# Two transformer blocks on one core: the last product as seven block products instead of eight

**Profiler page.** One profiled execution on the slowest core, in us unless ns is written; L12 is line 12 of the kernel. 1 busy time (PEld: TensorE's weight loads), 2 busy tenths in 40 slices (PEclk: granted clock), 3 DMA queues, 4 the chain that ended last, 5 costly groups with the idle time before them and its releaser, 6 DMA issues.

```text
span 1583.9 us, 19578 instructions
## 1 busy us (share of the span) xinstructions
PE 1571.2 (99%) x7591; PEld 1297.3 (82%) x7591; DVE 773.7 (49%) x1111; ACT 503.1 (32%) x750; POOL 709.4 (45%) x273
## 2 busy tenths in 40 slices
PE   9999999999999999999999999999999999999998
PEld 6887788888888988888888887886788988888886
DVE  5901589910165566666103489987673331023203
ACT  3012211210024443443224335237643432124312
POOL 5875189678771344545433002421142244344451
PEclk9999999999999999999999999999999999999999
DMA  6242032232324233332233131331134122223221
GB/s 226 80 133 80 1 111 82 80 122 91 106 98 116 80 107 93 92 106 88 98 106 115 56 106 57 103 80 28 28 107 133 54 91 95 106 83 104 106 89 71
DMA packets 123286, 147.00 MB, mean 93 GB/s; under 512 B 5144, under 2 KB 98376, under 8 KB 123209
## 3 DMA queue, kind: packets, MB, share of 16 engines
q1 hardware_dynamic: 121334, 141.05, 27.8%
q10 hardware_dynamic: 1874, 4.85, 1.0%
HBM read 143.79 MB, written 2.10 MB: 92 GB/s over the span
## 4 chain that ended last, share of the span: by engine, by line
PE 94%; POOL 2%; issue 1%; ACT 1%; DVE 1%; DMA 1%; DVEq 0%; SPq 0%; POOLq 0%; ACTq 0%
PE ps L669 29%; PE ps L670 29%; PE ps L671 29%; PE ps L824 3%; PE ps L899 2%; PE ps L1066 1%; POOL w_lo L622 1%; PE ps L887 1%; PE ps L1083 1%; POOL w_hi L617 1%; PE ps L958 1%; PE ps L920 0%; DMA raw<-in_w_up 0%; POOL spare_lo_out L622 0%; ACT probs_b L1420 0%
## 5 line engine op out<-in xcount | busy, mean ns | idle before, releaser
L622 POOL TENSOR_TENSOR w_lo<-raw,w_hi 128x1024 fp32r<-128x1024 f32 x224 | 558.3, 2513 | 707.6 <-ACT w_hi L1131 704.8
L669 PE MATMUL ps<-hT_hi,w_hi 128*128 128x512 f32 (+1 forms) x928 | 356.2, 384 | 0.8 <-POOL w_lo L622 0.5
L670 PE MATMUL ps<-hT_lo,w_hi 128*128 128x512 f32 (+1 forms) x928 | 354.8, 382 | 0.0
L671 PE MATMUL ps<-hT_hi,w_lo 128*128 128x512 f32 (+1 forms) x928 | 354.8, 382 | 0.0
L1131 ACT ACTIVATE w_hi<-raw 128x2048 fp32r<-128x2048 f32 (+1 forms) x87 | 165.0, 1896 | 241.3 <-PE ps L669 210.8
L669 PEld LDWEIGHTS ps<-hT_hi,w_hi 128*128 128x128 f32 x928 | 174.7, 188 | 37.2 <-issue 2.3
L671 PEld LDWEIGHTS ps<-hT_hi,w_lo 128*128 128x128 f32 x928 | 174.7, 188 | 33.9
L670 PEld LDWEIGHTS ps<-hT_lo,w_hi 128*128 128x128 f32 x928 | 174.8, 188 | 33.3
L617 POOL TENSOR_TENSOR w_hi<-raw,cells 128x2048 fp32r<-128x2048 f32 x35 | 129.6, 3703 | 126.3 <-PE ps L669 125.2
L671 PE MATMUL ps<-w_hi,f_lo 128*128 128x512 f32 x400 | 155.6, 389 | 0.0
L669 PE MATMUL ps<-w_hi,f_hi 128*128 128x512 f32 x400 | 155.6, 389 | 0.0
(11 more groups left out here) (316 smaller groups left out, 2185.7 us busy)
## 6 DMA issues: line engine op xcount, KB each, us to landing
raw<-in_w_in SPq DMA_DIRECT2D x86, 512.0 KB, 4.6
raw<-in_w_up SPq DMA_DIRECT2D x76, 512.0 KB, 4.6
raw<-in_w_down SPq DMA_DIRECT2D x54, 512.0 KB, 4.2
raw<-in_w_out SPq DMA_DIRECT2D x16, 512.0 KB, 4.3
raw<-in_w_ret_o SPq DMA_DIRECT2D x8, 512.0 KB, 4.1
raw<-in_w_sgu_o SPq DMA_DIRECT2D x8, 512.0 KB, 4.0
x<-in_x SPq DMA_DIRECT2D x4, 512.0 KB, 6.1
raw<-in_w_branch_b SPq DMA_DIRECT2D x4, 512.0 KB, 6.0
```

The source lines that it names most:

```text
L622: nc.gpsimd.tensor_tensor(lo[:, c], raw[:, s, c], hi[:, c].bitcast(f32), ALU.subtract).then_inc(unit_split, 1)
L669: first = nc.tensor.matmul(dst, a_hi, b_hi, start=start, stop=False)
L670: nc.tensor.matmul(dst, a_hi, b_lo, start=False, stop=False)
L671: return first, nc.tensor.matmul(dst, a_lo, b_hi, start=False, stop=stop)
```

**Old kernel.**

- median of 3 runs: 1584.16 us (1584.1 to 1584.23)
- the profiled execution, span: 1583.9 us
- TensorE matmuls busy: 1571.2 us, 99% of the span, 7591 of them
- VectorE, ScalarE, GpSimd busy: 773.7, 503.1, 709.4 us
- chain that ended last: TensorE 94%

**Reference program.**

```python
h2 = rmsnorm(x, mlp_norm_w[l])
u = jax.nn.relu(jnp.einsum('bld,df->blf', h2, w_up[l]))
x = x + jnp.einsum('blf,fd->bld', u * u, w_down[l])
...
return rmsnorm(x, final_norm_w)
```

**Modification.** w_down_2 is taken in four blocks q of 1024 rows. In each, the hidden rows are four blocks A (256 tokens by 512) and the weights four blocks B (512 by 512). Strassen's scheme in Winograd's form gives their product as seven block products instead of eight, of sums S of A blocks and sums T of B blocks, each with its own high and low parts; products of one chain accumulate in the same PSUM banks and are added to `x` after each. A product has 24 matmuls. Block q of w_down_2 comes after w_up_2 of q + 1, so units of w_up_2 stand between the blocks, save the last two. VectorE makes the sums, the low parts of the tokens and one weight low per block; GpSimd makes the other six. High parts are given two units ahead, in three slots.

```diff
+PRODUCTS = ("A11 B11", "A12 B21", "S1 T1", "S2 T2", "S4 B22", "S3 T3", "A22 T4")
+LOADS = ("B11", "B21", "B12", "B22")
+CHAIN = {0: "a", 1: "b", 2: "c", 3: "a", 4: "c", 5: "a", 6: "a"}
...
+TO_X = ((0, 0), (0, 0), (2, 1), (0, 1), (0, 1), (2, 1), (2, 0))
+VECTOR_LOW = 2
...
+    out = up[0][2:] + up[1]
+    for q in range(2, FF2_Q):
+        out += down[q - 2] + up[q]
+    return out + down[FF2_Q - 2] + down[FF2_Q - 1]
...
+RAW_SLOTS, W_SLOTS, A_SLOTS = 5, 3, 3
...
+HELD = {"B11": "B11", "B21": "B21", "B12": "B12", "B22": "B22", "T1": "B11", "T2": "B11", "T3": "B12", "T4": "B21"}
+ADDS = ("T1", "T2", "T3", "T4")
+TOKEN_SUMS = ("S3", "S1", "S2", "S4")
...
+            for v in range(len(STREAM)):
+                if low_count(v)[0]:
+                    continue
+                hi, lo = tail_slot(v)
+                pool.wait_ge(tail_hi, v + 1)
+                nc.gpsimd.tensor_tensor(lo[:, 0:UNIT // 2], tail_raw_of(v)[:, 0:UNIT // 2],
+                                        hi[:, 0:UNIT // 2].bitcast(f32), ALU.subtract)
+                nc.gpsimd.tensor_tensor(lo[:, UNIT // 2:UNIT], tail_raw_of(v)[:, UNIT // 2:UNIT],
+                                        hi[:, UNIT // 2:UNIT].bitcast(f32), ALU.subtract).then_inc(tail_low[0], 1)
...
-                for j in range(2 if half == 0 else 0, 8):
-                    unit_T(u + j, t + 2 * j, KT, 256, hT_hi, hT_lo)
-                long(f"down2_{half}", 8, f2_hi, f2_lo,
-                     ready=lambda k, half=half: pe.wait_ge(f2_made, 16 * half + k + 1))
...
+            def down2_product(v, q, n):
+                hi, lo = [w.rearrange("p (k n) -> p k n", k=4) for w in tail_slot(v)]
+                s = (7 * q + n) % A_SLOTS
+                await_low(pe, v)
+                pe.wait_ge(a_lo_made, 7 * q + n + 1)
+                for t in range(2):
+                    dst = claim_tail(2 * v + t)
+                    tok = slice(t * P, (t + 1) * P)
+                    for kk in range(4):
+                        first, last = three(dst, a_hi[:, s, kk, tok], a_lo[:, s, kk, tok], hi[:, kk, :], lo[:, kk, :],
+                                            n in OPENS and kk == 0, kk == 3, n not in OPENS)
+                        if t == 0 and kk == 0:
+                            first.then_inc(tail_started, 1)
+                    last.then_inc(tail_ready, 1)
...
+            def tail_high(v):
+                kind, q, j = STREAM[v]
+                if kind == "up":
+                    await_loaded(act, kind, q, j)
+                else:
+                    w = PRODUCTS[j].split()[1]
+                    if w[0] == "B":
+                        await_loaded(act, kind, q, w)
+                    else:
+                        act.wait_ge(weights_added, 4 * q + ADDS.index(w) + 1)
+                if v < 2:
+                    act.wait_ge(unit_started, U0["up2"] + 1)
+                else:
+                    act.wait_ge(tail_started, v - 1)
+                nc.scalar.activation(tail_slot(v)[0], tail_raw_of(v), ACT.Copy).then_inc(tail_hi, 1)
+            def token_high(v):
+                kind, q, n = STREAM[v]
+                a_n = 7 * q + n
+                name = PRODUCTS[n].split()[0]
+                if name[0] == "A":
+                    act.wait_ge(squared, 8 * q + 8)
+                else:
+                    act.wait_ge(tokens_added, 4 * q + TOKEN_SUMS.index(name) + 1)
+                if a_n >= A_SLOTS:
+                    before = START[(a_n - A_SLOTS) // 7] + (a_n - A_SLOTS) % 7
+                    act.wait_ge(tail_started, before + 2)
+                else:
+                    act.wait_ge(tail_started, 1)
+                nc.scalar.activation(a_hi[:, a_n % A_SLOTS, :, :], tokens_of(q, name), ACT.Copy).then_inc(a_hi_made, 1)
...
+            for at_v in range(N):
+                if at_v:
+                    square(at_v - 1, 1)
+                if at_v + 2 < N:
+                    tail_high(at_v + 2)
+                    if STREAM[at_v + 2][0] == "down":
+                        token_high(at_v + 2)
+                square(at_v, 0)
...
-                        await_psum(dve, t, i)
-                        if j:
-                            dve.wait_ge(f2_made, i * 8 + (16 * half + j))
-                        V.tensor_scalar(f2_t[:, j % 4, :], bank(t), 0.0, None, ALU.max).then_inc(evacuated[BANK[t]], 1)
-                        dve.wait_ge(f2_hi_made, i * 8 + (16 * half + j + 1))
-                        at_ = bass.ds(i * 8 + j, 1)
-                        V.tensor_tensor(f2_lo[:, at_, :], f2_t[:, j % 4:j % 4 + 1, :], f2_hi[:, at_, :].bitcast(f32),
-                                        ALU.subtract).then_inc(f2_made, 1)
...
+                    first, half = TO_X[j]
+                    row = x[:, first + k, half * S:half * S + S]
+                    dve.wait_ge(tail_taken, e)
+                    dve.wait_ge(tail_ready, e + 1)
+                    V.tensor_tensor(row, ps[:, TAIL_BANK[e], :], row, ALU.add).then_inc(tail_taken, 1)
...
+            def weight_sum(q, name):
+                out = raw_part(q, name)
+                if name == "T1":
+                    await_loaded(dve, "down", q, "B11")
+                    await_loaded(dve, "down", q, "B12")
+                    await_low(dve, START[q])
+                    made = V.tensor_tensor(out, raw_part(q, "B12"), out, ALU.subtract)
+                elif name == "T2":
+                    await_loaded(dve, "down", q, "B22")
+                    await_low(dve, START[q] + 2)
+                    made = V.tensor_tensor(out, raw_part(q, "B22"), out, ALU.subtract)
+                elif name == "T3":
+                    await_loaded(dve, "down", q, "B22")
+                    dve.wait_ge(weights_added, 4 * q + 1)
+                    made = V.tensor_tensor(out, raw_part(q, "B22"), out, ALU.subtract)
+                else:
+                    await_low(dve, START[q] + 1)
+                    dve.wait_ge(weights_added, 4 * q + 2)
+                    made = V.tensor_tensor(out, out, raw_part(q, "T2"), ALU.subtract)
+                made.then_inc(weights_added, 1)
+            def token_sum(q, name):
+                out = tokens_of(q, name)
+                if name == "S3":
+                    dve.wait_ge(squared, 8 * q + 8)
+                    if q:
+                        dve.wait_ge(a_lo_made, 7 * (q - 1) + 6)
+                    made = V.tensor_tensor(out, tokens_of(q, "A11"), tokens_of(q, "A21"), ALU.subtract)
+                elif name == "S1":
+                    dve.wait_ge(tokens_added, 4 * q + 1)
+                    made = V.tensor_tensor(out, out, tokens_of(q, "A22"), ALU.add)
+                elif name == "S2":
+                    dve.wait_ge(tokens_added, 4 * q + 2)
+                    dve.wait_ge(a_lo_made, 7 * q + 1)
+                    made = V.tensor_tensor(out, tokens_of(q, "S1"), out, ALU.subtract)
+                else:
+                    dve.wait_ge(tokens_added, 4 * q + 3)
+                    dve.wait_ge(a_lo_made, 7 * q + 2)
+                    made = V.tensor_tensor(out, out, tokens_of(q, "S2"), ALU.subtract)
+                made.then_inc(tokens_added, 1)
+            def token_low(v):
...
+                V.tensor_tensor(a_lo[:, a_n % A_SLOTS, :, :], tokens_of(q, PRODUCTS[n].split()[0]),
+                                a_hi[:, a_n % A_SLOTS, :, :].bitcast(f32), ALU.subtract).then_inc(a_lo_made, 1)
...
+            def weight_low(v):
+                hi, lo = tail_slot(v)
+                dve.wait_ge(tail_hi, v + 1)
+                V.tensor_tensor(lo, tail_raw_of(v), hi.bitcast(f32), ALU.subtract).then_inc(tail_low[1], 1)
...
+            for at_v in range(N - 1):
+                if at_v:
+                    take(at_v - 1, 1)
+                kind, q, n = STREAM[at_v]
+                coming = next((c for c in range(FF2_Q) if START[c] - at_v in (1, 2)), None)
+                if kind == "down" and n == 0:
+                    token_sum(q, "S2")
+                elif kind == "down" and n == 1:
+                    token_sum(q, "S4")
+                if kind == "down" and 1 <= n <= 3:
+                    weight_sum(q, ADDS[n])
+                if coming is not None:
+                    token_sum(coming, TOKEN_SUMS[2 - (START[coming] - at_v)])
+                if at_v + 2 < N and STREAM[at_v + 2][0] == "down":
+                    token_low(at_v + 2)
+                if coming is not None and START[coming] - at_v == 1:
+                    weight_sum(coming, "T1")
+                if kind == "down" and n == 0:
+                    weight_low(at_v + 2)
+                take(at_v, 0)
...
+            take(N - 2, 1)
+            for tt in range(2):
+                V.scalar_tensor_tensor(out_rows[:, tt, :], x[:, tt, :], root(tt), gain[:, 1, :],
+                                       ALU.mult, ALU.mult).then_inc(out_made, 1)
+            dve.wait_ge(tail_taken, 2 * N - 2)
+            for tt in (2, 3):
+                final_gain(tt, 1)
```

(232 more changed lines are left out.)

77 lines of the change are left out of this document (59 added, 18 removed).

**Estimate beforehand.** The prediction took TensorE to bound the stage. From 1584.2 us it subtracted 21.8 for matmuls, added 48 for delays in the blocks and 1.4 for the end: 1611.8, stated as 1611 us, range 1592 to 1626.

**After the run.** The kernel now needs 1.5% more time.

| | before | after |
|---|---|---|
| median | 1584.13 us (1584.01 to 1584.23, 4 runs) | 1607.72 us (1607.58 to 1609.46, 4 runs) |
| ratio to before | | 1.0151, 95% interval 1.0137 to 1.0166 |
| span of the profiled execution | 1583.9 us | 1607.6 us |
| matmuls | 7591 | 7495 |
| TensorE, VectorE, GpSimd busy | 1571.2, 773.7, 709.4 us | 1563.9, 916.2, 790.2 us |

A forecast was written before the change was run, and what follows sets the result against it.

The forecast's parts named there:

- The matmuls saved: In the w_down_2 blocks, 4 of 32 products left out at 5.44 us each: 21.8 us, all on the path.
- The exclusion: In the blocks, VectorE's SBUF-only sums and lows (about 25 us per block) do not overlap GpSimd's weight lows.
- The walk through a block: Operations in order from product 0's start: TensorE waits 5.5, 2.9, 2.9, 0.6 us; 12 us a block, 48 in all.
- 54 us of exclusive work less 17 done ahead: Per block, GpSimd's 29 plus VectorE's 25 us, not overlapping; some 17 us fit ahead of the first product.
- The place of the fourth product: In each block, T2 done at 13.6 us, GpSimd's halves at 21.8; TensorE wanted them at 16.3, waits 5.5 us.
- The end: Behind the last matmul, one more evacuation and gain, 0.69 us each: 1.4 us.
- The other side: In the blocks, engines hardly hold each other up; only late T2 costs, some 4 us each: 1580 us; faster 0.10.

**Why the prediction was right.**

**The main cause.** Forecast were 1611 us, measured 1607.7. The change makes seven products out of eight in each of four blocks of w_down_2, and the kernel slower, because VectorE's sums and low parts, which take both operands from SBUF, and GpSimd's low parts hold each other up, so that the weights of the products come late. With one of VectorE's operands taken from PSUM instead, and order and sizes kept (the values are then not the reference's), the kernel took 1579.9 us in place of 1607.7: 27.8 us. When the fourth product of each block also no longer needed its weight sum T2, it took 1564.1: another 15.8 us, the price of the chain through that sum once the hold-up is gone. Together 43.6 us, against 21.8 us of matmuls saved.

**The matmuls saved.** The prediction took 4 of 32 products away at 5.44 us each, 21.8 us, all on the path. With both causes of waiting removed the kernel was 20.3 us faster than before (1584.3 to 1564.1), which is the 21.8 less 1.3 us of longer end, within 0.2. Right.

**The exclusion.** That the two engines' loads do not overlap was read from a 512-element subtraction that took 0.69 us alone and 1.60 when it began inside GpSimd's work, though at that place it cost nothing. After the change, GpSimd's halves of 2.38 us took up to 4.46, and a token low of 1.22 took 3.42. With the PSUM operand every half was back at 2.4. The Trainium skill, page "SBUF — State Buffer", section "Who interferes with whom", says that a VectorE instruction with two SBUF inputs contends with a GpSimd instruction that reads SBUF, while one with at most one SBUF input, outside the two-port modes, does not. The run with the PSUM operand agrees, and gives the price: VectorE's busy time in the stage 192.0 against 139.7 us, GpSimd's 183.4 against 142.3.

**The walk through a block.** The prediction followed one block operation by operation and put 12 us of delay on each block, 48 in all; the blocks lost 10.9 and 9.6 us, and the last two, which stand back to back, 25.0: 45.5 in all. The delay had to come from the order of the work: by its own load alone, 54 us of exclusive work less 17 done ahead, a block would have needed 37 us beside 38.1 of matmuls, and no delay. After the change GpSimd did stand idle for 16.91 us at the head of the first block. The place of the fourth product was well read: T2 ended 13.2 us after the start of the block (13.6 in the walk), and GpSimd's low part at 20.9 (21.8, though the walk's own terms add up to 21.5).

The waits were mis-sized. The walk had 5.5, 2.9, 2.9 and 0.6 us; in the first block they were 4.45, 0.56, 1.97 and none, 7.0 together. Of the other 3.9 us some 3.4 went into slow matmuls: from 1336.6 to 1339.8 us, behind a wait, the granted clock was 0.50, the 1.2 GHz level, and starts lay 0.43 us apart in place of 0.23. The walk had no clock in it. It came out near the right total all the same, because GpSimd and VectorE, not TensorE, set when most products may start. From the start of the block, the fourth to sixth product began at 20.9, 28.7 and 36.4 us, where the walk's waits put them at 21.8, 30.1 and 38.5. With 18 matmuls that nobody reads filling each block's first wait, the clock behind the first of these waits stayed at 1.00 and the starts 0.42 to 0.43 us apart fell from 50 to 21 in all, but in the first block the next two products started at 28.7 and 36.4 us as before, and the kernel took 1609.4 us. Part of the agreement was luck. The walk had three blocks too long, by 1 to 2.4 us each (they lost 10.9, 9.6 and 11.1), and the third too short: it lost 13.9, of which 2.7 were a wait for an addition from PSUM before its last product, which the walk did not have.

**The clock.** The Trainium skill, page "TensorE: Matmul & The Clock Gate", Part 1, says that a clock gate passes half of the pulses after TensorE has been idle, and that it runs either at full or at half rate. The trace agrees: 1.00 in the stretches between the blocks, 0.50 from 1336.6 to 1339.8 after a wait of 4.45 us. By that rule alone every slow matmul would count as time lost. The run with the filled waits shows that they do not where another wait follows. Where none follows they do: without such a stretch the first block took 47.7 in place of 49.0 us.

**The end.** One more evacuation and gain behind the last matmul, 1.4 us: measured 7.1 against 5.8 us from the last matmul to the end of the span, 1.3.

**The other side.** The strongest way to a gain was that the two engines hardly hold each other up, at 1580 us. That is what the run with the PSUM operand gave, 1579.9. So the condition did not hold in the changed kernel, and the price put on it did: 15.8 us for the late T2, 4.0 a block. How it is made up was not foreseen. The wait was 2.7 us in each block, and the rest went mostly into slow matmuls behind it; in the traced execution, one of the longest (1583.6 us), a block lost 4.5 to 5.9 us.

**What the runs did not bear out.** Later I expected the release of the fourth product from T2 alone, with the hold-up kept, to bring 1572 to 1584 us. It took 1603.4. The two causes are not worth the same in either order: T2 is worth 4.3 us while the hold-up is there and 15.8 without it, and the hold-up 27.8 us while the product waits for T2 and 39.4 when it does not. With the hold-up, GpSimd's earlier start ran into VectorE's operations, T2 itself took 4.50 us in place of 2.28, and the product waited for its token low instead.

**What to carry to other kernels.**

Trading matmuls for additions is paid on the engines that make the operands: add up, for the stretch in which the products stand close, what these engines do and whether they can do it at once, and then walk through it in order, since here the sum alone fitted. Two SBUF operands on VectorE beside GpSimd reading SBUF counted here as if both ran on one engine; with one operand from PSUM they did not. And where another engine sets the pace, mending one dependency, or the clock behind one wait, of the engine on the path gained little: 4.3 us and nothing, where the hold-up was worth 27.8.

**What the runs showed of the hardware.**

- The profile counts the hold-up as busy time, on both engines: GpSimd 41 us and VectorE 52 us in the stage. VectorE's 35 busy of 43 us in the first block were partly waiting.
- The two engines take turns by whole instructions. A weight sum (T1, 2,048 elements) started inside GpSimd's half and took 4.48 us in place of 2.28, and GpSimd's halves grew by 1.0 or by 2.1 us, about one token low or one weight sum of VectorE.
- Reading one operand from PSUM cost VectorE nothing: 1.22 us for an operation of 1,024 elements in either form.
- Some executions differ by how many matmuls fall in a slow stretch: with the PSUM operand the runs lay between 1577.3 and 1583.9 us, with a mean granted clock of 0.998 in the shortest and 0.994 in the longest, and in its trace two blocks with the same wait of 2.7 us had 14 and 9 slow starts and lasted 43.9 and 42.8 us.
